# Score matmuls in visits of four key blocks, one softmax at a time, meta keys in one job, and the window bias added by VectorE

## The chip, the cores and the metric

One Trainium2 chip, all eight cores. Each core runs the whole block on one batch element, with no exchange between cores. The metric is the device time of the slowest core in microseconds.

## What is computed

A hybrid encoder block on 4096 tokens of width 1024, ahead of which stand 16 learned meta tokens:

```python
proj = rms_norm(h) @ w_in            # qa ka va | qb kb vb | gates ga gb
# branch A: 4 heads, two softmaxes each (64 wide q and k), all keys, v 128 wide
bias = -slopes * dist                # dist is 0 for the 16 meta keys
attn = softmax(q1 k1/8 + bias) - lam * softmax(q2 k2/8 + bias)
y_a  = rms_norm(attn @ v, subln) * (1 - lambda_init)
# branch B: 8 heads, 2 key heads, 16 meta keys and keys within 128 positions, a sink logit
y_b  = window_softmax(qb kb/8 + bias, sink) @ vb
h    = h + (sigmoid(ga) * (y_a @ w_ba) + sigmoid(gb) * (y_b @ w_bb)) @ w_o
h    = h + (silu(rms_norm(h) @ w_g) * (rms_norm(h) @ w_u)) @ w_d
out  = rms_norm(h)[16:]
```

Branch A's slopes are 1/4, 1/16, 1/64 and 1/256 for heads 0 to 3. Key blocks so far from the query tile that the bias is below -60 are left out, so head 0 has 6 to 8 blocks of 128 keys for a tile of 512 queries, head 1 has 12 to 20, and heads 2 and 3 all 32.

## The kernel before

**Stages.** First the projections of K, V and Q for all 33 token blocks go to DRAM scratch. Then one long stage begins in which TensorE alternates between two streams: the attention of query tile T (8 tiles of 512 queries), and the "fill", which is the gate projections (`G`, only beside tile 0) or, from tile 1 on, everything behind attention for tile T-1: branch outputs and gates (`Y`, line 920), output projection (`W`, 932), transposes (`tr`, 942), the FFN's gate and up (`gu`, 953) and down (`dn`, 968). The fill of the last tile runs alone at the end.

**Order of the work.** All of it is written out ahead of time by the class `Order`. It keeps one clock per engine and a time at which each result is ready, and at each turn gives TensorE the step that can start first; attention goes ahead of a transpose, that ahead of fill. Fill goes first only where its share of the tile lags behind attention's. A fill step is four matmuls of 512 columns. Every engine then walks the same list of steps in order, with semaphore waits. A tile's `Y` can only begin when branch B of that tile is transposed (`bt`) and the down projection of the tile ahead is done.

**Attention, before.** An item is one key block of one head. Its score step (lines 850 and 860) is two matmuls that use rows 0 to 63 and 64 to 127 of the array at the same time: in branch A the two softmaxes of a head, in branch B the two key heads. Three PSUM banks hold scores, three hold the sums over values, two are the ring for fill. ScalarE takes each score bank through `Exp` into one of two `Pt` buffers (1033 with a bias for off-diagonal blocks, 1036 without). For the four blocks on the diagonal VectorE first adds the distance bias to the bank (1150). In branch B TensorE itself writes the bias first, with two matmuls of the identity by a table (857), and the scores accumulate on it. Values: eight matmuls per item (876 in A, 129 columns; 882 in B, 65 columns). The 16 meta keys are an item of their own, with 16 rows, once per tile and head in A and once per 128 queries in B. When a group of blocks (below, diagonal, above) ends, VectorE scales and adds the three banks to `acc` (1172 to 1178); branch B is normalised at 1185, 1188 and 1193. GpSimd does the end of a head (`fin`) and the loads of q, K and V (1326 to 1333).

```python
if n > 0:
    pe.wait_ge(a_p, 2 * n - 1)
...
    ins = pe.matmul(PS3[:rows, sbank(n, s), :], lhsT=kt[s * 64:(s + 1) * 64, :],
                    rhs=QT[T % 2][s * 64:(s + 1) * 64, it["h"], :], start=True, stop=True)
```

The score step of item n waits for the first `Exp` of item n-1; `Exp` of item n waits for the values of item n-2.

Of the kernel before, what the change touches and what calls it, by code (L numbers as in the profile page):

```python
# [6 lines left out]
F32 = mybir.dt.float32  # L7
# [106 lines left out]
def attention_items():  # L114

    tiles = []
    n = grp = nbias = 0
    for T in range(8):
        items = []
        for hi, h in enumerate(HEADS):  # L120
            slope = SLOPE_A[h]
            below = [j for j in range(0, 4 * T) if slope * (128.0 * (4 * T - j - 1) + 1.0) < THR]
            above = [j for j in range(4 * T + 4, 32) if slope * (128.0 * (j - 4 * T - 4) + 1.0) < THR]
            groups = [("below", below), ("diag", [-1, 4 * T, 4 * T + 1, 4 * T + 2, 4 * T + 3]), ("above", above)]
            groups = [g for g in groups if g[1]]
            for gi, (gname, blocks) in enumerate(groups):
                for bi, blk in enumerate(blocks):
                    items.append(dict(br="A", n=n, T=T, h=h, kv=T * 4 + hi, gname=gname, blk=blk, first=(bi == 0),
                                      last=(bi == len(blocks) - 1), first_group=(gi == 0),
                                      last_group=(gi == len(groups) - 1), grp=grp, rows=16 if blk < 0 else 128,  # L130
                                      bias=(gname == "diag" and blk >= 0), nb=nbias,
                                      head_start=(gi == 0 and bi == 0), tile_start=(hi == 0 and gi == 0 and bi == 0)))
                    n += 1
                    nbias += 1 if items[-1]["bias"] else 0
                grp += 1
        for i in range(4 * T, 4 * T + 4):
            kinds = [(-1, -1)] + ([(0, i - 1)] if i > 0 else []) + [(1, i)] + ([(2, i + 1)] if i < 31 else [])
            for ti, (ty, j) in enumerate(kinds):
                items.append(dict(br="B", n=n, T=T, i=i, ty=ty, blk=j, first=(ti == 0), last=(ti == len(kinds) - 1),
                                  grp=grp, rows=16 if ty < 0 else 128, bias=False, nb=nbias, head_start=False,  # L140
                                  tile_start=False))
                n += 1
            grp += 1
        items[-1]["tile_end"] = True
        tiles.append(items)
    return tiles
# [41 lines left out]
def ring_job(step):  # L188
# [10 lines left out]
    if k in ("Y", "tr", "yt", "bt"):  # L199
        return step, True, True  # L200
# [3 lines left out]
class Order:  # L204
# [4 lines left out]
    def __init__(self, tiles):  # L209
        self.tiles = tiles  # L210
        self.steps = []
        self.at = dict(pe=0.0, act=0.0, dve=0.0, pool=0.0)
        self.ready = {("q", 0): 20.0}
        self.bank = [0.0, 0.0]
        self.jobs = 0
        self.of = {}
        self.later = []
        self.done = set()

# [8 lines left out]

    def emit(self, st):
        self.steps.append(st)  # L230
        self.done.add(st if st[0] not in "sv" else (st[0], st[1]["n"]))
        k, rd = st[0], self.ready
        if k == "s":
            it = st[1]
            n = it["n"]
            rd["s"] = self.run("pe", [("half", n - 1)], 0.84 if it.get("ty", -1) >= 0 else 0.41) + 0.15
            for half in range(2):
                if it["bias"]:
                    rd["b"] = self.run("dve", ["s"], 0.7) + 0.1
                rd["p", n] = self.run("act", ["b" if it["bias"] else "s", ("pv", n - 2)], 0.6) + 0.12  # L240
                if half == 0:
                    rd["half", n] = rd["p", n]
        elif k == "v":
            it = st[1]
            n = it["n"]
            rd["pv", n] = self.run("pe", [("p", n)] + ([("g", it["grp"] - 1)] if it["first"] else []), 0.455) + 0.15
            if it["last"] and it["br"] == "A":
                rd["g", it["grp"]] = self.run("dve", [("pv", n)] + (["accfree"] if it["first_group"] else []),
                                              1.4 if it["gname"] == "diag" else 1.85) + 0.1
                if it["last_group"]:  # L250
                    self.later += [("fin", it["T"], it["h"], kk) for kk in range(5)] + [("yt", it["T"], it["h"])]
            elif it["last"]:
                rd["g", it["grp"]] = rd["bt", it["i"]] = self.run("dve", [("pv", n)], 1.4) + 0.1
                self.later.append(("bt", it["T"], it["i"]))
        elif k == "fin":
            T, h, kk = st[1:]
            if kk == 0:
                rd["rr", T, h] = self.run("dve", [], 0.55) + 0.1
            elif kk == 1:
                rd["accfree"] = self.run("pool", [("rr", T, h)], 2.6) + 0.1  # L260
            elif kk == 2:
                rd["sq", T, h] = self.run("pool", [], 2.7) + 0.1
            elif kk == 3:
                rd["sum"] = self.run("dve", [("sq", T, h)], 0.7) + 0.1
                rd["ss", T, h] = self.run("pool", ["sum"], 1.9) + 0.1
            else:
                rd["yt", T, h] = self.run("dve", [("ss", T, h)], 1.0) + 0.1
        else:
# [8 lines left out]
            cost = {"yt": 0.33, "bt": 0.33, "tr": 0.6}.get(k, 0.867)  # L277
            if k == "dn" and st[4] == 5:
                cost = 0.434
# [3 lines left out]
            if k == "G":  # L283
                if st[1:4] == (0, 7, 1):
                    rd["q", 1] = rd["job"] + 25.0
                self.bank[b] = self.run("act", ["job"], 0.6) + 0.1
            elif k in ("yt", "bt"):
# [61 lines left out]
    def needs(self, st):  # L349

        k = st[0]
        if k == "yt":
            return [("yt", st[1], st[2])]
# [14 lines left out]
    def may(self, st):  # L368

        k, done = st[0], self.done  # L370
        if k == "v":
            it = st[1]
            if it["br"] == "A" and it["last"] and it["first_group"]:
                return not any(x[0] == "fin" and x[3] < 2 for x in self.later)
            if it["br"] == "B" and it["last"] and it["i"] >= 2:
                return ("bt", (it["i"] - 2) // 4, it["i"] - 2) in done
        elif k == "s":
            it = st[1]
            if it["tile_start"] and it["T"] == 1:
                return ("G", 0, 7, 1, 1) in done  # L380
        elif k == "fin" and st[3] == 4:
# [3 lines left out]
        elif k in ("yt", "bt"):  # L385
            if not (self.later[0] == st or all(x[0] not in ("yt", "bt") for x in self.later[:self.later.index(st)])):
                return False
            if k == "yt" and ("fin", st[1], st[2], 4) not in done:
                return False
# [13 lines left out]

    def when(self, st):

        k, rd = st[0], self.ready
        if k == "s":
            it = st[1]
            need = [("half", it["n"] - 1)] + ([("q", it["T"])] if it["tile_start"] else [])
        elif k == "v":  # L410
            it = st[1]
            need = [("p", it["n"])] + ([("g", it["grp"] - 1)] if it["first"] else [])
        elif k == "fin":
            need = [(None, ("rr", st[1], st[2]), None, ("sq", st[1], st[2]), ("ss", st[1], st[2]))[st[3]]]
# [14 lines left out]
    def build(self):  # L429
        att = []  # L430
        items = [it for tile in self.tiles for it in tile]
        for it in items:
            att.append(("s", it))
            if it["n"] > 0:
                att.append(("v", items[it["n"] - 1]))
        att.append(("v", items[-1]))
        fill = [st for T in range(-1, 8) for st in fill_steps(T)]

        weight = [0.0]
        for k, it in att:  # L440
            weight.append(weight[-1] + (0.5 if k == "v" else 1.3 if it["bias"] else 0.8))
        ends = [0] + [i + 1 for i, (k, it) in enumerate(att) if k == "s" and "tile_end" in it]
        share = []
        for i, (k, it) in enumerate(att):
            T = it["T"]
            lo, hi = weight[ends[T]], weight[ends[T + 1]]
            share.append(T + min(1.0, (weight[i] - lo) / (hi - lo)))
# [4 lines left out]
        a = f = 0  # L452
        inside = False
        while a < len(att) or f < len(fill) or self.later:
            now = self.at["pe"]

            taken = False
            for st in list(self.later):
# [4 lines left out]
                busy = now if st[0] == "fin" and st[3] in (1, 2) else self.at["dve"] if st[0] in ("fin", "rs", "fo") else now  # L463
# [10 lines left out]
            if a < len(att) and self.may(att[a]):  # L474
                options.append((max(now, self.when(att[a])), 0, "a"))
            turn = [st for st in self.later if st[0] in ("yt", "bt")]
            if not inside and turn and self.may(turn[0]):
                options.append((max(now, self.when(turn[0])), 1, "t"))
            if f < len(fill) and self.may(fill[f]):
                options.append((max(now, self.when(fill[f])), 2, "f"))  # L480
            if options:
                options.sort()
                first = [o for o in options if o[0] <= options[0][0] + 0.05]
                late = a < len(att) and f < len(fill) and part[f] < share[a] - 0.01
# [5 lines left out]
                if pick[2] == "a":  # L490
                    self.emit(att[a])
                    a += 1
                elif pick[2] == "t":
                    self.later.remove(turn[0])
                    self.emit(turn[0])
                else:
# [10 lines left out]
def ring_tables(steps):  # L507
# [7 lines left out]
    for st in steps:  # L515
# [3 lines left out]
        if name[0] == "G":  # L519
# [15 lines left out]
def build_nc():  # L535
# [20 lines left out]
    ident_d = din("ident", [128, 128], BF16)  # L556
    out = nc.dram_tensor("out", [SEQ, D], F32, kind="ExternalOutput").ap()
    w_scr = nc.dram_tensor("w_scr", [UNITS, 128, 2048], BF16, kind="Internal").ap()
    k_scr = nc.dram_tensor("k_scr", [4, 128, 4096], BF16, kind="Internal").ap()
# [1035 lines left out]
```

## Time and profile before

| | |
|---|---|
| median of 6 runs (lowest, highest) | 2655.4 us (2652.35 to 2657.53) |
| the profiled execution, its own time | 2658.78 us |
| its span, slowest core (2) | 2657.0 us |
| spans of the eight cores | 2634.7 to 2657.0 us |
| PE busy / DVE / ACT / POOL | 94% / 39% / 51% / 16% |
| chain that ended last | PE 83%, DMA 8%, DVE 4% |

PE is TensorE, DVE is VectorE, ACT is ScalarE, POOL is GpSimd, PEld the loads of TensorE's weights. A matmul's record runs from its start to when its result has left the array, so records overlap: the time that one costs the engine is read from start to start, not from its duration.

### The profile page before, as it was taken

The numbers are of one execution on the slowest core, as the hardware profiler recorded it, in microseconds if no ns is written. First come the engines' busy times: TensorE is split into PE (matmuls) and PEld (weight loads), VectorE is DVE, ScalarE is ACT, GpSimd is POOL, SyncE is SP. The second block draws the span as 40 slices with busy tenths as digits, with TensorE's granted clock in tenths as the row PEclk, the third lists the DMA queues.
The fourth block names the chain that finished last, engine by engine and source line by source line (L and its number), as shares of the span: only waits on it lengthen the run. The fifth ranks groups of instructions, "written<-read, shape, count | busy, mean of one in ns | idle before, by whom it ended". The sixth has DMA issues, their size and how long they took to land.

```text
span 2657.0 us, 50658 instructions; the slowest of 8 cores (2634.7 to 2657.0 us)
## 1 busy us (share of the span) xinstructions
PE 2497.4 (94%) x17296; PEld 1213.1 (46%) x17296; DVE 1048.7 (39%) x1899; ACT 1365.6 (51%) x2334; POOL 432.8 (16%) x589
## 2 busy tenths in 40 slices
PE   6999898999999999999999999999999999999798
PEld 3555344444444444444444444444444444444333
DVE  3443001022444444445344434443444354435432
ACT  2232274555565566556655665566556655664211
POOL 3111002012221211121022102210231022102200
PEclk9999999999999999999999999999999999999999
DMA  9965488773594643264336323732363336332642
GB/s 203 197 170 136 173 171 160 152 199 143 175 174 106 209 157 116 94 213 150 104 110 229 131 92 109 241 130 89 116 234 120 96 126 235 100 98 81 213 128 95
DMA packets 143442, 397.10 MB, mean 149 GB/s; under 512 B 13840, under 2 KB 51984, under 8 KB 139104
## 3 DMA queue, kind: packets, MB, share of 16 engines
q1 hardware_dynamic: 102512, 308.48, 36.0%
q0 software_dynamic: 40688, 85.39, 15.8%
q8 instruction: 152, 2.49, 0.4%
q14 instruction: 90, 0.74, 0.1%
HBM read 357.09 MB, written 88.64 MB: 168 GB/s over the span
## 4 chain that ended last, share of the span: by engine, by line
PE 83%; DMA 8%; DVE 4%; issue 2%; ACT 2%; POOL 0%; DVEq 0%; SPq 0%; ACTq 0%; POOLq 0%
PE psf L953 23%; PE psf L968 12%; PE psf L876 12%; PE psf L850 8%; PE psf L908 6%; PE psf L932 4%; DMA g_scr<-gst 4%; PE psf L920 4%; PE psf L811 2%; PE psf L784 2%; PE psf L796 2%; PE psf L808 2%; PE psf L857 2%; PE psf L860 1%; DMA sgG<-g_scr 1%
## 5 line engine op out<-in xcount | busy, mean ns | idle before, releaser
L1033 ACT ACTIVATE Pt<-psf,cst 128x512 bf16<-128x512 f32 x1160 | 733.7, 684 | 364.0 <-PE psf L850 361.0
L953 PE MATMUL psf<-mT,Wr 128*128 128x512 bf16 x2816 | 701.8, 381 | 8.2 <-DVE tg L1262 3.9
L1036 ACT ACTIVATE Pt<-psf 128x512 bf16<-128x512 f32 (+1 forms) x572 | 322.4, 591 | 363.3 <-DVE psf L1150 219.9
L876 PE MATMUL psf<-kvv,Pt 128*128 128x129 bf16 x5664 | 442.7, 222 | 22.8 <-DVE ybb L1193 7.3
L876 PEld LDWEIGHTS psf<-kvv,Pt 128*128 128x128 bf16 x5664 | 368.7, 98 | 188.6 <-issue 69.6
L953 PEld LDWEIGHTS psf<-mT,Wr 128*128 128x128 bf16 x2816 | 239.2, 98 | 299.6 <-issue 95.9
L968 PE MATMUL psf<-Wr,hidT 128*128 128x512 bf16 x1408 | 352.9, 380 | 0.5 <-issue 0.2
L850 PE MATMUL psf<-qt,kvk 64*128 64x512 bf16 x1416 | 277.5, 388 | 31.1 <-ACT Pt L1033 16.4
L908 PE MATMUL psf<-Zt,Wg 128*128 128x512 bf16 x1024 | 257.6, 387 | 20.5 <-ACT gst L1045 20.2
L1262 DVE SCALAR_TENSOR_TENSOR tg<-tg,psf 128x512 f32<-128x512 f32 x176 | 120.7, 686 | 307.7 <-ACT tg L1063 307.7
L1150 DVE SCALAR_TENSOR_TENSOR psf<-wtab,psf 128x512 f32<-128x512 f32 x256 | 165.1, 691 | 110.2 <-PE psf L850 109.8
L1332 POOL DMA_DIRECT2D kvk<-k_scr x32 | 19.8, 620 | 1052.6 <-PE psf L876 1052.6
L1266 DVE TENSOR_TENSOR hidT<-tg,psf 128x512 bf16<-128x512 f32 x176 | 121.1, 688 | 160.4 <-PE psf L953 155.8
L968 PEld LDWEIGHTS psf<-Wr,hidT 128*128 128x128 bf16 x1408 | 117.2, 98 | 137.9 <-issue 38.3
L850 PEld LDWEIGHTS psf<-qt,kvk 64*128 64x128 bf16 x1416 | 69.6, 93 | 235.7 <-issue 208.8
L1063 ACT ACTIVATE tg<-psf 128x512 f32<-128x512 f32 x176 | 105.0, 596 | 131.7 <-PE psf L953 131.1
L908 PEld LDWEIGHTS psf<-Zt,Wg 128*128 128x128 bf16 x1024 | 90.2, 99 | 127.1 <-issue 50.4
L1178 DVE SCALAR_TENSOR_TENSOR acc<-psf,cst,acc 128x258 f32<-128x258 f32 (+1 forms) x140 | 50.1, 425 | 248.1 <-PE psf L876 248.1
L920 PE MATMUL psf<-yT,Wr 128*128 128x512 bf16 x512 | 132.2, 392 | 13.1 <-DVE sgG L1236 7.4
L1045 ACT ACTIVATE gst<-psf 128x512 f32<-128x512 f32 x128 | 76.4, 597 | 117.0 <-DMA g_scr<-gst 61.7
L932 PE MATMUL psf<-Wr,mT 128*128 128x512 bf16 x512 | 127.2, 384 | 6.2 <-POOL mT L1399 5.5
L1283 POOL TENSOR_SCALAR stt<-stt 128x1 f32<-128x1 f32 (+1 forms) x97 | 22.8, 235 | 634.1 <-ACT junk L1071 258.2
(111 smaller groups left out, 2069.4 us busy)
## 6 DMA issues: line engine op xcount, KB each, us to landing
Wr<-w_scr SPq DMA_DIRECT2D x320, 512.0 KB, 4.3
g_scr<-gst SPq DMA_DIRECT2D x128, 256.0 KB, 4.5
sgG<-g_scr SPq DMA_DIRECT2D x64, 512.0 KB, 11.9
w_scr<-w_units POOLq DMA_DIRECT2D x40, 512.0 KB, 15.6
kvv<-v_scr POOLq DMA_DIRECT2D x16, 1032.0 KB, 9.2
xt<-x SPq DMA_DIRECT2D x32, 512.0 KB, 7.6
kvk<-k_scr POOLq DMA_DIRECT2D x16, 1024.0 KB, 6.5
h<-x SPq DMA_DIRECT2D x32, 512.0 KB, 5.8
```

The source lines that it names most:

```text
L850: ins = pe.matmul(PS3[:rows, sbank(n, s), :], lhsT=kt[s * 64:(s + 1) * 64, :], rhs=QT[T % 2][s * 64:(s + 1) * 64, it["h"], :], start=True, ...
L876: ins = pe.matmul(PS3[:, ob, oo:oo + 129], lhsT=Pt[n % 2][:rows, s, qb * 128:(qb + 1) * 128], rhs=va, start=(it["first"] and ri % 3 == 0), ...
L908: ins = pe.matmul(bank(rbank(name)), lhsT=Wg[:, c, br * 1024 + f * 128:br * 1024 + (f + 1) * 128], rhs=Zt[t][:, c, :], start=(c == 0), sto ...
L920: ins = pe.matmul(bank(rbank(st)), lhsT=w[:, c * 512 + (f % 4) * 128:c * 512 + (f % 4 + 1) * 128], rhs=yT[:, br * 4 + c, :], start=(c == 0 ...
L932: ins = pe.matmul(bank(rbank(name)), lhsT=mT[:, 4 * part + c, blk * 128:(blk + 1) * 128], rhs=w[:, c * 512:(c + 1) * 512], start=(part == ...
L953: ins = pe.matmul(bank(rbank(name)), lhsT=w[:, c * 256 + f % 2 * 128:c * 256 + (f % 2 + 1) * 128], rhs=mT[:, c, :], start=(c == 0), stop=( ...
L968: ins = pe.matmul(bank(rbank(name)), lhsT=hidT[:, f, blk * 128:(blk + 1) * 128], rhs=w[:, c * 512:(c + 1) * 512], start=(f == 0), stop=(f ...
L1033: act.activation(out=Pt[n % 2][:, half, :], in_=PS3[:, sbank(n, half), :], func=AF.Exp, scale=0.125, bias=cst[:, col:col + 1]).then_inc(a_ ...
L1036: act.activation(out=Pt[n % 2][:rows, half, :], in_=PS3[:rows, sbank(n, half), :], func=AF.Exp, scale=0.125).then_inc(a_p, 1)
L1150: ve.scalar_tensor_tensor(out=sb, in0=wtab[:, off:off + 512], scalar=-8.0 * SLOPE_A[it["h"]], in1=sb, op0=ALU.mult, op1=ALU.add).then_inc( ...
L1262: ve.scalar_tensor_tensor(out=tg[f % 2][:, :], in0=tg[f % 2][:, :], scalar=1.0, in1=bank(rbank(gate)), op0=ALU.add, op1=ALU.mult).then_inc ...
L1266: ve.tensor_tensor(out=hidT[:, f, :], in0=tg[f % 2][:, :], in1=bank(rbank(up)), op=ALU.mult).then_inc(v_free, 1)
```

## The change

Scores are now made in **visits** of up to four units. A unit is one key block of one softmax (A) or of one key head (B) and fills one of four PSUM banks. A visit's units go in pairs, one in rows 0 to 63 and one in rows 64 to 127. In A the two softmaxes of a head are two **passes**, each over all blocks. Two neighbouring pairs of key blocks are therefore folded into the two halves of the partitions (`k_scr` is laid out anew), and q is loaded twice, plain (`QN`) and with its halves swapped (`QS`).

```diff
-                if n > 0:
-                    pe.wait_ge(a_p, 2 * n - 1)
+                    for pair, need in v["pairs"]:
+                        if need > 0:
+                            pe.wait_ge(a_p, need)
+                        for u in pair:
+                            c, at = u["blk"] // 2 % 2, u["blk"] // 4 * 256 + u["blk"] % 2 * 128
+                            q = QN if c == s else QS
+                            ins = pe.matmul(bank(u["bank"]), lhsT=KV_K[kp % 3][c * 64:(c + 1) * 64, at:at + 128],
+                                            rhs=q[c * 64:(c + 1) * 64, h, :], start=True, stop=True)
+                        ins.then_inc(t_s, 1)
```

Branch B's identity matmuls go; VectorE adds the table to the finished bank, one instruction per unit:

```diff
-                        for g in range(2):
-                            pe.matmul(PS3[:, sbank(n, g), :], lhsT=ident[:, :], rhs=bwt[:, it["ty"], g, :],
-                                      start=True, stop=False, skip_group_check=True)
...
+                if u["br"] == "B":
...
+                    ve.tensor_tensor(out=bank(u["bank"]), in0=bwt[:, u["ty"], u["g"], :], in1=bank(u["bank"]),
+                                     op=ALU.add).then_inc(v_b, 1)
```

The meta keys of all heads and both softmaxes are one ring job per tile in each branch (`mA` four matmuls of 512 columns, `mB` four of 128), with a block-diagonal stationary operand, and one `Exp` of 128 rows each. Their values (`VmA`, `VmB`) are stacked eight times and masked, so that the value matmuls of a meta key have 128 rows:

```diff
+            elif k == "mA":
...
+                for h in range(4):
+                    pe.wait_ge(d_q[h], 48 * (T + 1))
+                    ins = pe.matmul(bank(rbank(st)), lhsT=KmA[:, h * 128:(h + 1) * 128], rhs=QN[:, h, :],
+                                    start=(h == 0), stop=(h == 3))
+                ins.then_inc(t_job, 1)
```

`Exp` writes to one of eight `Pt` buffers (one unit each) and waits for the values of eight units back. The value sums take two banks in place of three; a group is now one softmax (A), and VectorE takes its two banks one after the other, the first already when the values of the first two query blocks are done:

```diff
+                    for qb in range(4):
+                        if x["first"] and grp > 0 and qb in (0, 2):
+                            pe.wait_ge(v_g, 2 * grp - 1 + qb // 2)
+                        at = qb % 2 * 129
+                        ins = pe.matmul(PS3[:, 4 + qb // 2, at:at + 129], lhsT=pt[:, qb * 128:(qb + 1) * 128], rhs=va,
+                                        start=(x["first"] and qb in (0, 2)), stop=x["last"], skip_group_check=True)
+                        if x["last"] and qb == 1:
+                            ins.then_inc(t_half, 1)
```

The evacuation is one instruction of 258 elements per bank for a diagonal group and two of 129 for the others. Branch B is normalised per key head. `fin` has seven steps in place of five. K is loaded per pass into three buffers of half the size, q per head into a single buffer once the head's second pass is scored, V as before. The GpSimd queue thus issues three q loads per tile and head, one of K per pass, one of V per head and one of qb per tile:

```diff
+            if k == "s" and "pass_end" in st[1]:
+                T, h, s = st[1]["pass_end"]
+                kp = 2 * (4 * T + HEADS.index(h)) + s
+                po.wait_ge(t_s, pass_pairs[T, h, s])
+                if kp + 3 < 64:
+                    load_k(kp + 3)
+                if s == 1 and T < 7:
+                    po.wait_ge(a_free, freed(("mA", T)))
+                    load_q(T + 1, h)
```

`Order` lists the exps, the biases, the visits and the value steps each by themselves. It reckons a visit at 0.2 us and 0.216 us per pair, lets it start 0.3 us before its second pair's banks are free, and loads that make q ready at 8 us. In the first stage, K goes to scratch in four transfers per tile in place of one, and VectorE and ScalarE make the stacked and block-diagonal meta operands with some 30 small instructions. The bias table `bwt` is loaded after the gates of tile 0 in place of ahead of them.

## Rows read from the trace of the kernel before

**Rows 1.** The page's head and its part 1, busy time by engine.

```profile
span 2657.0 us, 50658 instructions; the slowest of 8 cores (2634.7 to 2657.0 us)
PE 2497.4 (94%) x17296; PEld 1213.1 (46%) x17296; DVE 1048.7 (39%) x1899; ACT 1365.6 (51%) x2334; POOL 432.8 (16%) x589
```

**Rows 2.** Busy time by stage: start:end, length, then busy us (instructions) of each engine.

```profile
core 2: us, PE busy (x) PEld busy (x) DVE busy (x) ACT busy (x) POOL busy (x), PEclk, DMA share, GB/s
300.70:661.50 360.80, 328.56 (x2111) 151.86 (x2109) 48.55 (x116) 195.32 (x337) 46.32 (x61) 0.98 0.73 175
...
1183.10:1442.90 259.80, 250.29 (x1864) 123.06 (x1865) 118.88 (x224) 155.63 (x262) 46.26 (x58) 1.00 0.44 143
...
2479.60:2657.00 177.40, 155.03 (x688) 65.37 (x688) 64.78 (x88) 22.33 (x38) 16.62 (x24) 0.94 0.41 137
```

**Rows 3.** TensorE in order of time: start, length, matmuls merged, tile 1 beside gate/up fill.

```profile
1041.74 1.03 PE L953 MATMUL psf<-mT,Wr 128*128 128x512 bf16 x4
1042.70 0.39 PE L850 MATMUL psf<-qt,kvk 64*128 64x512 bf16 x2
1043.03 1.04 PE L953 MATMUL psf<-mT,Wr 128*128 128x512 bf16 x4
1043.90 0.62 PE L876 MATMUL psf<-kvv,Pt 128*128 128x129 bf16 x8
...
2608.78 38.15 PE L968 MATMUL psf<-Wr,hidT 128*128 128x512 bf16 x176 [0.17 <-issue]
```

**Rows 4.** Groups by line and shape: score, bias-by-identity and value matmuls, and their weights.

```profile
L850 PE MATMUL psf<-qt,kvk 64*128 64x512 bf16 x1416 | 277.5, 388 | 31.1 <-ACT Pt L1033 16.4 <-ACT Pt L1036 13.8
L857 PE MATMUL psf<-bwt,ident 128*128 128x512 bf16 x188 | 56.1, 380 | 0.0
L860 PE MATMUL psf<-qtb,KTb 64*128 64x512 bf16 x188 | 36.7, 387 | 0.0
L850 PE MATMUL psf<-qt,Kmeta 64*16 64x512 bf16 x64 | 12.2, 379 | 0.8 <-ACT Pt L1033 0.8
L860 PE MATMUL psf<-qtb,KTb 64*16 64x512 bf16 x64 | 12.2, 379 | 0.7 <-ACT Pt L1036 0.4
L850 PEld LDWEIGHTS psf<-qt,kvk 64*128 64x128 bf16 x1416 | 69.6, 93 | 235.7 <-issue 208.8
```

**Rows 5.** The same view: VectorE's bias, evacuation and normalisation, and ScalarE's exps.

```profile
L1033 ACT ACTIVATE Pt<-psf,cst 128x512 bf16<-128x512 f32 x1160 | 733.7, 684 | 364.0 <-PE psf L850 361.0 <-issue 0.3
L1150 DVE SCALAR_TENSOR_TENSOR psf<-wtab,psf 128x512 f32<-128x512 f32 x256 | 165.1, 691 | 110.2 <-PE psf L850 109.8
L1178 DVE SCALAR_TENSOR_TENSOR acc<-psf,cst,acc 128x258 f32<-128x258 f32 x84 | 38.0, 480 | 248.1 <-PE psf L876 248.1
L1178 DVE SCALAR_TENSOR_TENSOR acc<-psf,cst,acc 128x129 f32<-128x129 f32 x56 | 16.8, 343 | 0.0
L1193 DVE TENSOR_TENSOR ybb<-psf,d 128x256 bf16<-128x256 f32 x64 | 24.3, 420 | 5.5 <-DVE d L1188 5.2 <-PE psf L899 0.2
```

**Rows 6.** ScalarE in order of time, beside rows 3: the gaps ahead of its exps.

```profile
1043.20 1.27 ACT L1033 ACTIVATE Pt<-psf,cst 128x512 bf16<-128x512 f32 x2 [0.48 <-PE psf L850]
1044.35 0.60 ACT L1063 ACTIVATE tg<-psf 128x512 f32<-128x512 f32 x1
1044.94 1.26 ACT L1033 ACTIVATE Pt<-psf,cst 128x512 bf16<-128x512 f32 x2
1047.55 1.27 ACT L1033 ACTIVATE Pt<-psf,cst 128x512 bf16<-128x512 f32 x2 [1.35 <-PE psf L850]
```

**Rows 7.** Busy time in branch B's part of tile 2 (columns as in rows 2).

```profile
1142.30:1179.40 37.10, 36.36 (x293) 15.87 (x292) 15.19 (x35) 21.91 (x41) 9.45 (x15) 1.00 0.50 173
```

**Rows 8.** Waits: the gate stage's start (300.7 to 500 us), then TensorE's in tiles 1 to 7.

```profile
ACT gst L1045 <- DMA g_scr<-gst: 55.4, 21, 9.0
...
PE psf L850 <- ACT Pt L1036: 13.8, 30, 1.4
PE psf L850 <- ACT Pt L1033: 7.6, 14, 1.2
```

**Rows 9.** DMA issues: K and q loads by GpSimd's queue: count, KB each, us to landing; and what one costs GpSimd.

```profile
kvk<-k_scr POOLq DMA_DIRECT2D x16, 1024.0 KB, 6.5
qt<-qa_scr POOLq DMA_DIRECT2D x8, 512.0 KB, 9.3
kvk<-k_scr POOLq DMA_DIRECT2D x6, 256.0 KB, 3.7
...
L1332 POOL DMA_DIRECT2D kvk<-k_scr x32 | 19.8, 620 | 1052.6 <-PE psf L876 1052.6
```

More of the change, by code:

```diff
@@ L149, in kv_range @@
+        for at in range(0, len(seq), 4):
+            visit(seq[at:at + 4], lambda u: u["g"])
+        visits[-1]["tile_end"] = True
+    for n, x in enumerate(pvs):
+        x["v"] = n + 1
+    return units, visits, pvs
 def kv_range(T, h):
@@ L218, in __init__ @@
         self.done = set()
+        self.exps = []
+        self.biases = []
+        self.metas = [("mA", 0), ("mB", 0)]
+        self.pv_of = {x["e"]: x["v"] for x in pvs if not x["meta"]}
     def run(self, engine, need, cost):
@@ L230, in emit @@
         self.steps.append(st)
-        self.done.add(st if st[0] not in "sv" else (st[0], st[1]["n"]))
-        k, rd = st[0], self.ready
+        self.done.add((k, st[1]["m"] if k == "s" else st[1]["v"]) if k in "sv" else st)
         if k == "s":
[L234 to L242, printed above, removed]
-        elif k == "v":
[L244 to L254, printed above, removed]
@@ new lines, in emit @@
+            v = st[1]
+            t = max(self.at["pe"], max(rd.get(("p", need), 0.0) for pair, need in v["pairs"][:1]))
+            t += 0.1
+            for pair, need in v["pairs"]:
+                t = max(t, rd.get(("p", need), 0.0)) + 0.216
+                rd["s", pair[0]["pair"]] = t + 0.15
+            self.at["pe"] = t + 0.1
+            self.exps += v["units"]
+            self.biases += [u for u in v["units"] if u["bias"]]
+            if "pass_end" in v and v["pass_end"][1:] == (0, 1) and v["T"] < 7:
+                rd["q", v["T"] + 1] = t + 8.0
@@ L402, in may, with metas_used @@
         return True
+    def metas_used(self, T, br):
+        last = max(x["v"] for x in self.pvs if x["meta"] and x["br"] == br and x["T"] == T)
+        return ("v", last) in self.done
     def when(self, st):
@@ L429, in build @@
     def build(self):
[L430 to L436, printed above, removed]
+        visits, pvs = self.visits, self.pvs
         fill = [st for T in range(-1, 8) for st in fill_steps(T)]
         weight = [0.0]
-        for k, it in att:
-            weight.append(weight[-1] + (0.5 if k == "v" else 1.3 if it["bias"] else 0.8))
-        ends = [0] + [i + 1 for i, (k, it) in enumerate(att) if k == "s" and "tile_end" in it]
+        for v in visits:
+            weight.append(weight[-1] + sum(2.0 if u["bias"] else 1.7 for u in v["units"]))
+        ends = [0] + [v["m"] + 1 for v in visits if "tile_end" in v]
         share = []
[L444 to L447, printed above, removed]
+        for v in visits:
+            lo, hi = weight[ends[v["T"]]], weight[ends[v["T"] + 1]]
+            share.append(v["T"] + min(1.0, (weight[v["m"]] - lo) / (hi - lo)))
+        share.append(8.0)
         part = []
@@ L451, in build @@
             part += [T + 1 + i / len(mine) for i in range(len(mine))]
-        a = f = 0
+        a = b = f = 0
         inside = False
-        while a < len(att) or f < len(fill) or self.later:
+        while a < len(visits) or b < len(pvs) or f < len(fill) or self.later or self.exps:
             now = self.at["pe"]
+            self.flush(now + 0.05)
             taken = False
@@ L682, in build_nc @@
     NJ1 = len(jobs1)
-    tiles = attention_items()
-    steps = Order(tiles).build()
+    units, visits, pvs = attention_tables()
+    steps = Order(units, visits, pvs).build()
     ring, ring_no = ring_tables(steps)
```

742 lines of the change are left out of this document (476 added, 266 removed).

## Prediction

> **What bounds the kernel now.** I read the busy times first: TensorE works 94% of the span, ScalarE 51%, VectorE 39%, GpSimd 16% [rows 1]. Then the stages, cut at the first matmul of each tile's `Y`: 300.7 us of projections, 361 us of gates beside attention tile 0, seven tiles of about 260 us, and 177 us of fill alone. In a typical tile TensorE is idle for 9.5 of 259.8 us, while ScalarE works 156 and VectorE 119 [rows 2]. So from 300 to 2480 us the time is TensorE's list of work; the other engines matter only as latency. Of the eight tile-long stages the first is looser: ScalarE waits 55 us there for gate tiles to be written out [rows 8], and TensorE is idle 32 of 361 us [rows 2].
>
> Last I took TensorE's real price per step, start to start. Matmuls of 512 columns in a row: (38.15 - 0.38) / 175 = 0.216 us each [rows 3, 4]. Four of them start at 1041.74 and would free the array at 1042.60, but the score pair starts at 1042.70; it has two matmuls of 512 columns in parallel, yet the next step starts 0.33 us later, at 1043.03 [rows 3]. A score visit thus costs 0.10 + 0.33, about 0.42 us, of which some 0.22 is streaming and **0.20 is the change between half-height and full-height use of the array**, in and out. Value matmuls cost (0.62 - 0.22) / 7 = 0.057 us each [rows 3] and change in number nowhere.
>
> **TensorE's sum.** Before, visits are 1416/2 + 64/2 in A and 188/2 + 64/2 in B [rows 4], 866 in all: 866 x 0.42 = 364 us, plus 188 identity matmuls x 0.216 = 41 us, together 405 us. After, from the code's loops: A has 1416 units in 356 visits and 712 pairs, B 188 units in 48 visits and 94 pairs. 404 x 0.20 = 81 us; 806 x 0.22 = 177 us; `mA` 8 x 4 x 0.216 = 7 us; `mB` 8 x 4 x 0.057 = 2 us. Together 267 us. **138 us less.** By stage: 17.5 us in each of seven tiles, 15.5 us in the gate stage.
>
> The one price in it that the trace does not show is a second pair right behind a first: no two pairs are adjacent. Its lower end is 0.216 us of streaming. Its upper end is a whole visit again, 0.42 us, so 402 second pairs could cost 80 us more. I take 0.22, because nothing changes shape between the pairs, and weights of the full array (98 ns each, for the same rows as the running matmul) hide entirely in the 0.216 us steps; the 64-row ones last 93 ns [rows 4].
>
> **What the others gain and lose.** ScalarE: 112 exps fewer (128 meta exps of 16 rows become 16), some 65 us, all beside TensorE, so worth nothing directly. VectorE: 188 bias adds at 0.69 = +130 us [rows 5]; evacuation of 56 off-diagonal groups was 3 x 0.48 + 2 x 0.34 = 2.1 us and becomes eight pieces of 0.34 = 2.7 us, +35 us; normalisation and `fin` in halves +20 us. It ends near 1235 us, under half of the span, and is hidden in A. In **B it is not quite**: that part of a tile lasts 37.1 us with VectorE at 15.2 [rows 7]. Added are 24 x 0.69 + 4 x 0.36 = 18 us, giving 33. TensorE's work there falls by 12 x (0.43 + 0.42) + 4 x 0.42 - 6 x 0.20 - 12 x 0.22 = 8 us, to 29. So VectorE is late there by up to 4 us. The fill may run ahead of attention, and the next tile's scores may start, so about half is hidden: +2 us a tile, +14 us. If the cover fails it is 28.
>
> Waits that go: TensorE waits 21 us for exps ahead of score steps in tiles 1 to 7 [rows 8], as two `Pt` buffers and three banks couple it closely to ScalarE. Eight buffers and exps planned at their true 0.684 us should remove some half, -10 us. Waits that come: q is single-buffered, and `mA` and the first visit of a tile wait for it. It is issued behind K; GpSimd pays 0.62 us an issue, 2.5 us for the four, and 256 KB land in 3.7 us, 1 MB in 6.5 [rows 9]: 8 to 10 us after the last A visit, where the plan has 8. TensorE walks in order, so behind a late `mA` everything queues. But branch B's 29 us lie between, and only `mA` and `mB` themselves can be early: up to 2 us a tile, taken at 1, +7 us. GpSimd's queue gets 200 attention loads where it had 80, 120 x 0.6 = +72 us [rows 9] on an engine at 16%; it stands in their wait for a score semaphore, with `fin` and the root steps behind it, but in the plan's order.
>
> **Gate stage.** Of its 15.5 us I count half as lost, since ScalarE waits for gate writes there [rows 8] and fewer attention steps mean the same writes in less time: +8 us. `mA` of tile 0 now wants all heads' q ahead of the first values; the loads are as many bytes as before. First stage: more small meta instructions and K writes in 512-byte rows, beside matmuls: between 0 and +5 us, taken +3. The last 177 us don't change.
>
> **Sum:** 2657.0 - 138 + 14 - 10 + 7 + 8 + 3 = 2541 us of span. The profiled run's own time is 1.8 us above its span and 3.4 us above the median: about **2540 us**, 4.3% faster.
>
> **Rivals.** (a) *The second pair's weights are not hidden.* The in-flight matmuls use the same rows, and the pair stands behind a semaphore wait, so its weights may only load when it is released. 402 x 0.093 = 37 us [rows 4]: 2577. For it: each pair now has a wait of its own ahead of it. Against: full-height weights hide. The Trainium skill ("TensorE: Matmul & The Clock Gate", Part 3) says that weights overlap running matmuls only where the row group differs, or, in Part 2, where they go to the background weight buffer; by the first half the sum would be this rival's, by the second the forecast's, and the spacing of full-height matmuls agrees with the second.
>
> (b) *ScalarE's chain takes part of the gain.* All four banks of a visit must be read before the next visit is complete, so ScalarE idles once per visit, where TensorE finishes a fill step. The gap is 0.48 to 1.35 us in the rows [rows 6], once per two exps now, once per four then. A visit's cycle: 4 x 0.684 + gap = 3.2 to 4.1 us; one with biases 4 x 0.69 + 0.6 + gap = 3.8 to 4.7 us. A tile: 38 x 3.2 + 14 x 3.8 = 175, or 38 x 4.1 + 14 x 4.7 = 222 us, plus tanh 22 x 0.6 and squares 8 x 1.25, 23 us: **198 to 245 us**, against 242 us of TensorE's stage less the saving. Usually hidden, but with no room at the upper end; if a third of the gain goes this way, 2590.
>
> (c) *The same chain becomes the bound: slower.* The point from which it decides is a mean gap g with 38 x (2.74 + g) + 14 x (3.36 + g) + 23 = 260, g = 1.65 us. A visit that stands between its pairs, a fill step of 0.96 us and a late bias together could reach 1.8 us: a tile of 268 us, 7 x 8 = +56, less the gate stage's 8: 2705. Against it: every gap in the rows is shorter. The Trainium skill ("TensorEngine Tiling (Array Packing)", Performance Considerations) warns that packing speeds up TensorE but not the emptying of PSUM, which may become the bottleneck; by that rule this rival holds, and the trace so far, with ScalarE at 51%, speaks for it only in B.
>
> (d) *Decoupling gives more.* If idle time falls from 10 to 4 us a tile and B's delay is hidden: 2541 - 14 - 7 - 30 = 2490.
>
> (e) *The pairs don't run side by side*, and nothing is won: 806 x 0.216 more, +174 us, 2715. The halves and banks of a pair differ as before, so I give this 1 in 100.
>
> **Numbers.** Forecast (2515 to 2560) 0.48, (a) 0.14, (b) 0.14, (c) 0.08, (d) 0.15, (e) 0.01. Under 0.2% (5 us) a measurement of this kernel cannot tell from no change. All of forecast, (a), (b) and (d) are faster by far more; a weak (c) of about 2650 to 2660 is the only way to no change, 0.02. Slower 0.07, faster 0.91; I shade these to 0.90, 0.03 and 0.07. The range takes in (d), (a), (b) and the price of a second pair up to 0.32 us: 2488 to 2612.
>
> **What would show it.** Right: a second pair starts 0.22 us behind the first, a visit of four costs about 0.63 us, TensorE busy near 2370 us, tiles of some 244 us, idle still near 10 us a tile, VectorE busy 1235. (a): 0.31 us between pairs. (b) and (c): ScalarE near gapless beside TensorE's idle time, TensorE waiting for `Pt` at score steps by over 10 us a tile. Wrong altogether: idle time of TensorE above 25 us a tile, whatever its cause, or waits for q at `mA` of over 3 us.

## The result

The changed kernel takes 2620.63 us (median of 5; 2607.64 at the lowest) against 2655.4 us before: a ratio of **0.9859, interval 0.9838 to 0.9880**, 1.4% faster. The prediction said 2540 us and a range of 2488 to 2612. In some executions of most kernels here the cores of one die or both show a lower granted clock and take some per cent longer (one of these five, 2908.09 us); ratios and intervals leave them out.

The page's head, part 1 and the clock in 40 slices of the span (tenths of full speed; before it is 9 in every slice), after:

```profile
span 2621.0 us, 55030 instructions; the slowest of 8 cores (2588.1 to 2621.0 us)
PE 2408.2 (92%) x17044; PEld 1217.5 (46%) x17044; DVE 1208.8 (46%) x2406; ACT 1298.1 (50%) x2233; POOL 500.9 (19%) x710
...
PEclk9999999999999899989998999799989998999799
```

TensorE's records sum to 89 us less than before [rows 1], VectorE's to 160 more. The new thing is the clock row: once per tile a slice falls. The stages, cut as before [rows 2]; the gate stage, tile 2's stage, and the fill alone:

```profile
300.10:658.90 358.80, 317.60 (x2099) 154.38 (x2100) 68.56 (x172) 187.58 (x323) 59.99 (x86) 0.95 0.74 180
1172.20:1431.70 259.50, 240.90 (x1832) 124.68 (x1832) 138.53 (x288) 147.40 (x248) 54.23 (x73) 0.95 0.47 147
2446.50:2621.00 174.50, 155.23 (x688) 64.82 (x688) 64.65 (x88) 22.33 (x38) 16.59 (x24) 0.94 0.36 121
```

Tile 2 takes as long as before. TensorE is idle 18.6 us in it, against 9.5 [rows 2], and granted 0.95 of its clock, against 1.00. Over all seven tiles 1818.1 us became 1787.6, 4.4 us a tile where 17.5 were to be won. The same view of tile 2 in pieces: up to the first branch B visit, then branch B's part, and this part again in two, up to the end of the tile's fill and from there to the next tile's first fill:

```profile
1172.20:1384.60 212.40, 207.22 (x1557) 107.80 (x1558) 104.56 (x213) 126.01 (x211) 43.49 (x58) 0.98 0.41 129
1384.60:1431.70 47.10, 33.68 (x277) 16.88 (x276) 33.96 (x75) 21.39 (x37) 10.73 (x16) 0.82 0.74 228
1384.60:1406.20 21.60, 21.20 (x164) 10.13 (x164) 15.46 (x38) 9.87 (x18) 7.74 (x11) 1.00 0.46 134
1406.20:1431.70 25.50, 12.47 (x114) 6.75 (x112) 18.50 (x38) 11.52 (x21) 2.99 (x5) 0.67 0.98 307
```

Before, the stretch from the end of the tile's fill to the next tile's first fill was 5.6 us long:

```profile
1437.30:1442.90 5.60, 3.52 (x44) 2.31 (x43) 2.81 (x8) 4.83 (x8) 1.96 (x4) 1.00 0.98 358
```

**The gain of tile 2 is given back in its last 25.5 us** (below: the tail). The fill is finished at 1406.2, branch B is not. TensorE does 12.5 us of work there at a mean granted clock of 0.67, so about two thirds of the stretch at 1.2 GHz, and VectorE with 18.5 us is the busiest. What happens in it, in order of time; rows of TensorE, VectorE and ScalarE:

```profile
1410.00 0.38 PE L1082 MATMUL psf<-ident,ybb 128*128 128x128 bf16 x4
...
1410.49 0.42 DVE L1441 COPY yT<-psf 128x512 bf16<-128x512 bf16 x1 [0.63 <-PE psf L1082]
1410.83 3.67 DVE L1488 SCALAR_TENSOR_TENSOR h<-h,stt,gfin 128x1024 f32<-128x1024 f32 x3
...
1414.42 2.48 DVE L1357 TENSOR_TENSOR psf<-bwt,psf 128x512 f32<-128x512 bf16 x4
1415.20 2.39 ACT L1226 ACTIVATE Pt<-psf 128x512 bf16<-128x512 f32 x4 [5.59 <-DVE psf L1357]
...
1415.94 0.38 PE L1050 MATMUL psf<-Vb,Pt 128*128 128x65 bf16 x4 [5.56 <-ACT Pt L1226]
```

Four scores are ready since 1407. Their biases stand in VectorE's queue behind three final scalings of the tile ahead (1488, `fo`); ScalarE waits 5.59 us for the first bias, TensorE 5.56 us for the first exp. Waits of this size (5.5 to 5.8 us) at this place stand in four more tiles, of 3.4 to 3.7 us in two others.

The visits themselves are as reckoned. TensorE, in order of time:

```profile
1183.04 1.31 PE L1037 MATMUL psf<-kvv,Pt 128*128 128x129 bf16 x20
1184.28 0.39 PE L1005 MATMUL psf<-qn,kvk 64*128 64x512 bf16 x1
1184.29 0.39 PE L1005 MATMUL psf<-qs,kvk 64*128 64x512 bf16 x1
1184.51 0.38 PE L1005 MATMUL psf<-qn,kvk 64*128 64x512 bf16 x1
1184.51 0.38 PE L1005 MATMUL psf<-qs,kvk 64*128 64x512 bf16 x1
1184.82 1.90 PE L1103 MATMUL psf<-yT,Wr 128*128 128x512 bf16 x8
...
1189.26 1.03 PE L1066 MATMUL psf<-qtb,KmB 128*128 128x512 bf16 x4
```

The second pair starts 0.22 us behind the first, the next step 0.54 us behind the visit: with 0.10 us on the way in (twenty value matmuls at 0.057 us would free the array at 1184.18), 0.64 us for four units where two visits cost 0.84 [rows 3]. The last row shows a slip of the section on the change: `mB` streams 4 x 128 queries per matmul, 512 columns and not 128.

The waits of TensorE over the whole run (us in total, times, longest), the heads of the list that matter:

```profile
PE psf L1050 <- ACT Pt L1226: 54.9, 45, 5.8
...
PE psf L1050 <- DVE ybb L1407: 14.4, 20, 1.5
...
PE psf L1058 <- DMA qs<-qa_scr: 9.3, 1, 9.3
...
PE psf L1005 <- DMA kvk<-k_scr: 3.0, 1, 3.0
```

The first two are branch B's values. The last two are one place, the start of the gate stage: 12.3 us in which TensorE stands for K and then for q.

In the seven tiles alone, TensorE's waits for exps ahead of A's value steps (876, now 1037) and score steps (1005); two rows from before and three from after:

```profile
PE psf L876 <- ACT Pt L1036: 2.3, 11, 0.2
PE psf L876 <- ACT Pt L1033: 1.9, 10, 0.2
...
PE psf L1037 <- ACT Pt L1223: 12.8, 19, 1.5
PE psf L1005 <- ACT Pt L1226: 0.6, 3, 0.2
PE psf L1037 <- ACT Pt L1226: 0.5, 2, 0.3
```

### The profile page after: what moved, and what is told of

Read it like the earlier page. It is cut to its first block, busy times and chain, and to the rows that moved or that the text cites. A ratio compares the mean times of both kernels' runs of the same rounds, so it can differ in the third digit from the quotient of the medians.

```text
span 2621.0 us, 55030 instructions; the slowest of 8 cores (2588.1 to 2621.0 us)
## 1 busy us (share of the span) xinstructions
PE 2408.2 (92%) x17044; PEld 1217.5 (46%) x17044; DVE 1208.8 (46%) x2406; ACT 1298.1 (50%) x2233; POOL 500.9 (19%) x710
## 4 chain that ended last, share of the span: by engine, by line
PE 83%; DMA 6%; DVE 5%; issue 3%; ACT 2%; POOL 1%; SPq 0%; DVEq 0%; ACTq 0%; POOLq 0%
PE psf L1136 24%; PE psf L1037 12%; PE psf L1151 11%; PE psf L1005 7%; PE psf L1091 6%; PE psf L1103 5%; PE psf L1115 4%; DMA g_scr<-gst 3%; PE psf L939 2%; PE psf L966 2%; PE psf L963 2%; PE psf L951 2%; PE psf L1050 1%; DMA xt<-x 1%; PE psf L1014 1%
## 5 line engine op out<-in xcount | busy, mean ns | idle before, releaser
L1136 PE MATMUL psf<-mT,Wr 128*128 128x512 bf16 x2816 | 665.6, 382 | 8.5 <-DVE mT L1469 6.0
L1226 ACT ACTIVATE Pt<-psf 128x512 bf16<-128x512 f32 x444 | 256.6, 597 | 351.0 <-DVE psf L1357 159.1
L1037 PE MATMUL psf<-kvv,Pt 128*128 128x129 bf16 x5664 | 408.6, 221 | 20.3 <-ACT Pt L1223 16.1
L1136 PEld LDWEIGHTS psf<-mT,Wr 128*128 128x128 bf16 x2816 | 255.4, 98 | 347.2 <-issue 89.7
L1151 PE MATMUL psf<-Wr,hidT 128*128 128x512 bf16 x1408 | 335.2, 379 | 5.6 <-DVE hidT L1479 2.7
L1005 PE MATMUL psf<-qn,kvk 64*128 64x512 bf16 x708 | 220.4, 388 | 9.2 <-ACT Pt L1223 5.3
L1005 PE MATMUL psf<-qs,kvk 64*128 64x512 bf16 x708 | 220.3, 388 | 7.0 <-ACT Pt L1226 6.1
L1551 POOL DMA_DIRECT2D kvk<-k_scr x64 | 38.4, 601 | 682.8 <-PE psf L1005 678.9
L1357 DVE TENSOR_TENSOR psf<-bwt,psf 128x512 f32<-128x512 bf16 x188 | 120.8, 689 | 39.3 <-PE psf L1014 38.5
L1449 DVE SCALAR_TENSOR_TENSOR sgG<-sgG,psf 128x512 f32<-128x512 f32 x128 | 87.9, 687 | 81.6 <-PE psf L1103 78.9
```

Source lines behind the costliest of these rows:

```text
L1005: ins = pe.matmul(bank(u["bank"]), lhsT=KV_K[kp % 3][c * 64:(c + 1) * 64, at:at + 128], rhs=q[c * 64:(c + 1) * 64, h, :], start=True, stop ...
L1037: ins = pe.matmul(PS3[:, 4 + qb // 2, at:at + 129], lhsT=pt[:, qb * 128:(qb + 1) * 128], rhs=va, start=(x["first"] and qb in (0, 2)), stop ...
L1136: ins = pe.matmul(bank(rbank(name)), lhsT=w[:, c * 256 + f % 2 * 128:c * 256 + (f % 2 + 1) * 128], rhs=mT[:, c, :], start=(c == 0), stop=( ...
L1151: ins = pe.matmul(bank(rbank(name)), lhsT=hidT[:, f, blk * 128:(blk + 1) * 128], rhs=w[:, c * 512:(c + 1) * 512], start=(f == 0), stop=(f ...
L1226: act.activation(out=Pt[u["e"] % 8][:, :], in_=bank(u["bank"]), func=AF.Exp, scale=0.125).then_inc(a_p, 1)
L1357: ve.tensor_tensor(out=bank(u["bank"]), in0=bwt[:, u["ty"], u["g"], :], in1=bank(u["bank"]), op=ALU.add).then_inc(v_b, 1)
```

## The experiments

Theory 1: sharing. The order gives fill to attention by the weights of the score units, and a branch B unit weighs 2.0 where an A unit has 1.7 (2.0 on the diagonal). So 13% of a tile's fill stands beside B, as with the weights of the kernel before, and B's chain (bias on VectorE, exp, values, normalisation in halves) now takes 47 us, where this part was 37 us long [rows 7]. The rival: that chain bounds the tile wherever the fill stands.

All are compared with the kernel before; the changed kernel has 0.9859.

**e1, only B's weight**

```diff
-            weight.append(weight[-1] + sum(2.0 if u["bias"] else 1.7 for u in v["units"]))
+            weight.append(weight[-1] + sum(4.0 if u["br"] == "B" else 2.0 if u["bias"] else 1.7 for u in v["units"]))
```

> Only the weight of a branch B unit in the sharing of fill between visits changes, 2.0 to 4.0, so that more of a tile's fill stands beside branch B. Theory 1 (each tile ends with about 25 us in which branch B runs alone because the fill beside it has run out, and TensorE idles and falls to half clock there): tiles of about 245 us in place of 258, granted clock back to 0.98 or more, 2525 to 2560 us. Theory 2 (the chain of attention, exps and biases, bounds a tile at some 258 us wherever the fill stands): 2610 to 2630 us, the waits move into branch A. Theory 3 (VectorE bounds branch B also beside fill): B's part grows from 47 us by the fill's own VectorE work, tiles of 252 us, about 2580 us.

2555.4 us, ratio 0.9632 (0.9614 to 0.9649): theory 1's range, for one number in the planner, and outside those of the other two (2610 to 2630, about 2580). Tiles take 246 us on average; the granted clock rises to 0.975, not quite the 0.98 expected. Tile 2, and what is left of its tail behind the fill:

```profile
1152.30:1405.00 252.70, 235.86 (x1801) 122.77 (x1833) 138.68 (x288) 146.47 (x248) 54.42 (x73) 0.97 0.46 151
1390.00:1405.00 15.00, 9.15 (x82) 5.20 (x83) 9.27 (x25) 9.88 (x18) 4.05 (x8) 0.77 0.99 332
```

The tail falls from 25.5 to 15 us. (Of this core's matmuls 32 have no record in this tile, so its TensorE sum is too small; the text does not use it.) The instructions of VectorE are the same 288 and 138.7 us as after the change, so VectorE's work did not bound the tile.

**e2, the final scaling behind the biases**

```diff
+                if st[0] == "fo" and self.biases:
+                    continue
```

> Only the final scaling of the tile ahead (fo, 1.28 us each on VectorE, three in a row) is held back while a bias waits to be added. Theory 1: the 5.6 us stall ahead of the first exps of branch B's tail goes in each of six tiles, 4 to 5 us a tile, 2585 to 2600 us; the tail itself stays. Theory 2: as the chain bounds a tile in VectorE and ScalarE's order, the same 4 to 5 us. If the stall was only a place where the tail's slack showed: 2615 to 2625 us.

2586.85 us, 0.9751 (0.9732 to 0.9770), as both theories had it: 28 us, 4 a tile, for the order of two kinds of instruction on VectorE. It parts them little, but shows the 5.6 us wait to be a cost and not a sign of slack.

**e3, branch B's bias on TensorE again**

```diff
                         for u in pair:
+                            pe.matmul(bank(u["bank"]), lhsT=ident[:, :], rhs=bwt[:, u["ty"], u["g"], :],
+                                      start=True, stop=False, skip_group_check=True)
+                    for pair, need in v["pairs"]:
+                        for u in pair:
...
-                                            rhs=QTb[g * 64:(g + 1) * 64, :, q0:q0 + 128], start=True, stop=True)
+                                            rhs=QTb[g * 64:(g + 1) * 64, :, q0:q0 + 128], start=False, stop=True,
+                                            skip_group_check=True)
```

> One part of the change undone: in branch B TensorE writes the bias table with identity matmuls ahead of the visit's pairs, and VectorE adds nothing there. All else as changed. TensorE gets 41 us of work back, VectorE loses 120 us. Theory 1 with VectorE's biases as what makes branch B's chain long: the tail shrinks from 25 us to 5 to 10, tiles of 244 to 250 us, 2560 to 2590 us. If the biases on VectorE are not what makes the tail: 2620 + 41 = about 2660 us.

2573.84 us, 0.9695 (0.9664 to 0.9726). The planner reckons the identities too; B's weight stays 2.0. The part of the change that takes 41 us off TensorE cost (0.9859 - 0.9695) x 2655 = 44 us net here: undoing it alone is faster. Its bias adds made the bare chain longer, as theory 1 says. The tail of tile 2 falls to 15 us, not to the 5 to 10 expected, so the adds are a part of its length and not all of it:

```profile
1401.20:1416.30 15.10, 10.82 (x113) 6.62 (x114) 8.80 (x21) 9.03 (x16) 1.56 (x4) 0.89 0.96 304
```

**e9, the same on top of a right sharing** (against e6, below)

> e6 with branch B's bias on TensorE again (identity matmuls, as in e3). With the fill shared rightly, the 41 us of matmuls should count in full and VectorE's 120 us should be hidden: 25 to 41 us more than e6, 2570 to 2586 us. If VectorE in branch B still sets the end of each tile in e6: the same as e6 or less, 2520 to 2550 us.

2590.18 us, 0.9755 (0.9740 to 0.9770): 41 us slower than e6 by the ratios, 45 by the medians, and 4 us above the range of the first case. So the sign of one and the same edit depends on the sharing: with the fill beside B, VectorE's adds are hidden and the 41 us count in full.

**e4, q due later at the start**

```diff
-        self.ready = {("q", 0): 12.0, ("qb", 0): 14.0}
+        self.ready = {("q", 0): 26.0, ("qb", 0): 28.0}
```

> Only the time at which the plan takes tile 0's q as loaded changes, 12 to 26 us (qb 14 to 28), so that gates fill the start. Theory: the 12 us in which TensorE stands at the first score visit and at the meta job go, 6 to 12 us less, 2608 to 2614 us, as gate writes take a part of it back. If the gate stage is bound by its writes alone: no difference, 2620 us.

2606.04 us, 0.9827 (0.9806 to 0.9848): 8 us better by the ratios, 14.6 by the medians (2 us below the range), and the intervals of the ratios overlap. In the profile the waits for K and q are gone. The gate stage is 334 us on the slowest core where it was 359; that compares two cores that differ in more than this wait, and in the mean of the eight cores it is 331.0 us where it was 344.2:

```profile
307.00:641.10 334.10, 312.92 (x2099) 154.15 (x2100) 68.33 (x172) 187.76 (x324) 60.22 (x86) 0.98 0.73 190
```

**e6, e1 with e2 and e4**

> e1, e2 and e4 in one kernel: branch B's weight 4.0, the final scaling behind the biases, q due at 26 us. If the three losses lie in different stretches (sharing in tiles 1 to 7, the scaling in B's tail, q in the gate stage): e1 less 12 to 14 us for q and less 0 to 15 us for what is left of the tail, 2525 to 2543 us. If they are one slack counted three times: about e1, 2550 to 2556 us.

2544.95 us, 0.9599 (0.9581 to 0.9618), 2 us above the range of the first case. e1 and e4 add up (9 us less than e1 by the ratios, 10 by the medians); of e2 little is left: the seven tiles take 1720 us in the mean of the eight cores, where e1 has 1722.

**e8, weight 5.0**

> As e6, with a weight of 5.0 for branch B's units. In e1 the fill of a tile still ends 15 us ahead of branch B. If holding back more fill fills that: 5 us less a tile than e6 in branch B, less what branch A then lacks, 2500 to 2535 us. If branch A's part becomes bound by ScalarE's chain, for which more attention has to be done in less time: the same as e6 or 5 to 15 us more.

Ratio 0.9574 (0.9546 to 0.9601), about 2540 us. The interval overlaps e6's, as the second case has it, and the time is some 5 us above the first case's 2500 to 2535: more weight alone does not clearly help further. That ScalarE's chain is the reason was not shown.

**e10 and e11, the share read some visits behind**

Once the last score visit of a tile is out, the share jumps to the next tile, and all fill that was held back comes ahead of the values of branch B's last eight units. (The planner of the kernel before gave the value steps a share too, 0.5 each; the changed one gives shares to score visits alone.) With

```diff
-                late = a < len(visits) and f < len(fill) and part[f] < share[a] - 0.01
+                late = a < len(visits) and f < len(fill) and part[f] < share[max(a - 4, 0)] - 0.01
```

it is held until these values are done. Both kernels are e6 with this edit (weights 3.0 in e10; 4.0 and two visits in e11).

> e6 with branch B's weight 3.0 and the share read four visits behind, so that a tile's fill is held until branch B's values and not only its scores are done. If the idle 12 to 15 us between the end of a tile's fill and the next tile's first matmul are a matter of sharing: 5 to 8 us less a tile than e8 (2537), 2490 to 2515 us. If they are the latency of branch B's last values, normalisation and transposes, which no fill can cover once it has ended: 2530 to 2550 us.

> As e10, with a weight of 4.0 and two visits. By the first theory of e10 between e8 and e10, 2505 to 2530 us; by the second 2530 to 2550 us.

e10: **2519.0 us, 0.9483 (0.9465 to 0.9501)**; e11: 2529.51 us, 0.9533 (0.9517 to 0.9550). e10 is 4 us above the first theory's range and clear of the second. e11's median is in the first theory's range, but its interval ends above 2530, so it does not part the two. e10 is 100 us faster than the changed kernel with the same instructions in another order, and beats both kernels. It holds e2's and e4's edits as well; by the profiles, 98 us of the difference lie in the seven tiles (1690.0 against 1787.6 us), where e2's edit is worth 2 us once the weight is raised. In it the next tile's first fill matmul starts 0.2 us after the last one of the tile before:

```profile
1380.14 0.38 PE L1153 MATMUL psf<-Wr,hidT 128*128 128x512 bf16 x1
1380.36 1.03 PE L1105 MATMUL psf<-yT,Wr 128*128 128x512 bf16 x4
```

The slowest core's profile lacks 304 of its 17044 matmul records. The seven tiles together, before (core 2) and in e10 on core 7, where none is missing, and e10's tile 2:

```profile
661.50:2479.60 1818.10, 1739.31 (x12834) 855.76 (x12834) 824.40 (x1548) 1064.25 (x1790) 323.77 (x410) 0.99 0.45 143
643.30:2332.30 1689.00, 1624.60 (x12563) 838.82 (x12562) 950.71 (x1970) 990.74 (x1679) 375.50 (x503) 0.99 0.50 156
1125.20:1370.50 245.30, 235.79 (x1838) 121.56 (x1837) 138.06 (x287) 147.92 (x251) 53.13 (x73) 0.99 0.48 156
```

**e5, one pair per visit** (on e1)

```diff
-        v = dict(m=len(visits), units=[], pairs=[], T=chunk[0]["T"], br=chunk[0]["br"])
         for pair in pairs:
+            v = dict(m=len(visits), units=[], pairs=[], T=chunk[0]["T"], br=chunk[0]["br"])
+            at = len(visits) % 2 * 2
...
-                u["bank"] = len(v["units"])
+                u["bank"] = at + len(v["units"])
...
-        visits.append(v)
+            visits.append(v)
```

> The heavier branch B share of e1, and every visit split into its pairs: one pair of score matmuls per visit, in banks 0 and 1 or 2 and 3 by turns, as many score matmuls as before. 806 visits in place of 404. If the change of the array's height costs 0.20 us per visit and TensorE's work sets the time: 402 x 0.20 = 80 us more than e1 (2555), less 0 to 20 us as ScalarE is fed more evenly, 2615 to 2640 us. If ScalarE's chain per visit of four sets the time: the same as e1 or less, 2530 to 2560 us.

2581.76 us, 0.9729 (0.9706 to 0.9751): 26 us more than e1, outside both ranges. TensorE's records grow by 55 us (2359.9 to 2415.4; both cores lack some 290 records, and on the cores with all of them the mean grows by 58). A visit of one pair still costs what it did before, 0.33 us from its start to the next step (1179.97 to 1180.30 in its trace). Four blocks a visit are worth a third of what their 80 us say, at least with this sharing. In the profiles, idle time falls by 2 to 3 us a tile (14.4 to 12.5 on the slowest cores, 11 to 8 on those with all records), the gate stage is 6 us shorter in the mean of the eight cores and the clock is at 0.98 to 0.99 where e1 has 0.975; what causes each of these was not separated.

**e7, TensorE kept busy in the tail**

```diff
...
+                if alone and x["br"] == "B":
+                    if x["first"]:
+                        pe.wait_ge(v_g, 2 * grp - 1 + x["g"])
+                    for _ in range(6):
+                        pe.matmul(PS3[:, 4 + x["g"], 264:512], lhsT=ident[:, :], rhs=KTb[:, 0:248], start=True, stop=True,
+                                  skip_group_check=True)
```

The added matmuls start sums of their own in the value banks, and the output then most likely lacks parts of branch B's sums in the tail; only the time is read.

> The changed kernel, and in the stretches where branch B runs alone at a tile's end six matmuls without use (248 columns, into columns of the value banks that nothing reads) ahead of each value step, some 70 a tile, so that TensorE does not fall idle there. Adds work, takes none away. If the half clock is a cost of its own (slower value and score matmuls in the tail and slower first matmuls of the next tile): granted clock back to 0.98, 4 to 8 us less a tile, 2570 to 2595 us. If the half clock only marks idle time that the chain sets: 2615 to 2650 us, as the added matmuls stand ahead of steps that are waited for.

2620.88 us, 0.9881 (0.9861 to 0.9900), not told apart from the changed kernel; the page and the same tile with its tail:

```profile
PE 2456.4 (94%) x17746; PEld 1276.9 (49%) x17746; DVE 1209.7 (46%) x2406; ACT 1298.0 (50%) x2233; POOL 502.1 (19%) x710
```

```profile
1161.30:1424.60 263.30, 249.70 (x1934) 133.52 (x1935) 138.66 (x288) 147.48 (x248) 54.54 (x73) 0.97 0.44 145
1395.50:1424.60 29.10, 21.50 (x216) 15.67 (x215) 18.50 (x38) 11.70 (x22) 3.27 (x6) 0.88 0.94 337
```

702 matmuls more (100 a tile, not the 70 of the expectation) raise the granted clock from 0.96 to 0.98 and win nothing; the tail of tile 2 is 3.6 us longer, and the seven tiles take 1799.8 us where the changed kernel has 1787.6. The expected gain of 4 to 8 us a tile is excluded for this way of keeping busy. Whether the half clock has a small price that the added work took back stays open.

## Why the prediction was wrong

- **TensorE's work: right.** 138 us were predicted, 17.5 a tile. In e10, whose clock is close to that of before, the seven tiles have 1624.6 us of TensorE records (core 7, above) against 1739.3. That is 16.4 us a tile (14.5 in tile 2). A second pair costs 0.22 us, so rival (a) is out; the pairs run side by side, so (e) is too. The Trainium skill ("TensorE: Matmul & The Clock Gate", Part 2) has weights pulled ahead where they go to the background weight buffer; the 0.22 us agree with that half of the rule. `mB` was sized at 2 us and is 7, 0.6 us a tile.
- **The step that failed** is this one: "The fill may run ahead of attention, and the next tile's scores may start, so about half is hidden: +2 us a tile". I compared VectorE's sum in B with TensorE's sum in B, 33 against 29 us, as if the fill beside it were given. It is not: the order hands it out by weights, and these gave B the same 13% as before, when TensorE's own matmuls filled B. Fill that runs ahead is no cover later. The sum itself was right: 33 us were forecast for VectorE, and it has 33.96 in B's part of tile 2. The part lasts 47.1 us all the same, for bias, `Exp`, values and normalisation wait for one another, and three final scalings stand in the queue ahead of four biases (e2: 28 us). So even "If the cover fails it is 28" was too small. The seven tiles were predicted at 1707 us and took 1787.6, the whole miss of 80 us (the other stages cancel: gates 5.5 us longer than predicted, the first 3.6 and the last 2.9 shorter). Of the 11.5 us a tile, some 5 are idle time (17.8 us, where 11.2 + 1.6 were reckoned) and 6.6 are longer records of TensorE (237.6 us, where 248.5 - 17.5 were), most likely those at 1.2 GHz, as nearly all are gone in e10 (232.1 us). The run that settles the cause is e1: one weight of the sharing, the same instructions, 60 us back by the ratios and 65 by the medians. e10 brings the tiles below the forecast (1690.0 us), with e2's and e4's edits in it too.
- **Rivals (b) and (c)** had the right suspect, the chain behind the scores, in the wrong place: they priced one gap per visit over the whole tile. In A the chain costs little (TensorE is idle 5 of 212 us there); in B the wait is for VectorE's queue, not for ScalarE (5.59 us ahead of the first exp above). The Trainium skill ("TensorEngine Tiling (Array Packing)", Performance Considerations) warns of emptying PSUM as the next bottleneck. The tail, with VectorE at 18.5 of 25.5 us, looks like it, but e1 and e10 get the time back with VectorE's work unchanged.
- **The smaller terms.** Waits for exps ahead of A's score steps fall from 21 us in tiles 1 to 7 [rows 8] to under 1, but those ahead of A's value steps rise from 4.2 to 13.3. Together they fall by some 12 us, where 10 were taken. Waits for q in the tiles did not appear (7 us taken); the one of 9.3 us at tile 0's `mA` is over the 3 us that the prediction named as a sign of being wrong. The gate stage kept 2 us of its 15.5 on the slowest cores (360.8 to 358.8), not half. The cores differ: in the mean of the eight it is 355.5 us before and 344.2 after, 11.3 us kept, but the time of the kernel is the slowest core's. I said that the loads were "as many bytes as before". For q they are twice as many, in twelve issues where there was one, and the last of them is issued 7 us behind the first (305.40 and 312.31). The plan had q at 12 us and it came at 26. TensorE stands for K and q 12.3 us on this core, 9.2 in the mean of the eight; without that (e4) the stage is 13 us shorter in the mean. The first stage cost nothing, not 3 us.
- **(d)**, 2490 us with idle time down to 4 us a tile: e10 goes that way, to 2519 us, but through the sharing, and TensorE is still idle 9.2 us a tile in it (core 7).

## What to carry to other kernels

When work moves off the engine that bounds the kernel, look at what the schedule puts beside the place it moves to: a stretch whose cover is rationed by weights or costs must have these set anew, or the gain comes back as a bare tail. Price a stretch by its chain with no cover and ask how much cover it is given, not by the busiest engine's sum. And an edit's sign can turn with the sharing (e3 against e9), so undo a part only on top of a schedule that is right for it.

## What the runs showed of the hardware

- Going from full to half height of the array and back costs 0.20 us per visit (0.10 in, and 0.54 - 2 x 0.22 out, at 1184.28 above), and pairs within a visit cost only their streaming, 0.22 us.
- Keeping TensorE artificially busy where it idled brought the granted clock back from 0.96 to 0.98 and no time (e7: 2620.88 us against 2620.63). The clock row was a good pointer to the place, not a measure of the loss.
